# Three bank pairs for the keys, one bank for all transposes, and x loads in another order

## The edit

The values get seven products ahead of the first key instead of five, and the other 13 are spread evenly over the 20 key steps. The keys use three pairs of banks in turn (0, 4, 2), and `turn` follows three steps behind its product instead of two. The values have banks 5 and 6 while they run ahead, and bank 6 alone later. The transposes of x and those of the keys share bank 7, so each waits until the other has been copied out. Tile 7 of x is loaded from GpSimd's queue, behind the key weights, and tile 6 ahead of them; in the later part, the second loads of x stand six places behind the output product instead of two in SyncE's order. The banks of the last query products and of the first gates are exchanged to fit.

```diff
-    NXP = 7
+    NXP = 8
...
-        return (2, 0, 6, 4)[(m - NE) % 4] if m >= NE else 4 if m == 19 else 2 * (m % 2)
+        return (2, 0, 4, 6)[(m - NE) % 4] if m >= NE else (0, 4, 2)[m % 3]
+
+    def value_bank(e):
+        return 5 + e % 2 if e < LEAD else 6
...
-    LEAD = 5
-    FRONT = {e: e + LEAD for e in range(10)}
-    FRONT.update({11: 15, 13: 16, 15: 17, 17: 18, 19: 19})
+    LEAD = 7
+    FRONT = {}
+    for e in range(NE):
+        if (NE - LEAD) * (e + 1) // NE > len(FRONT):
+            FRONT[e] = LEAD + len(FRONT)
+    XSTEP = {FRONT[e] + 1: e for e in FRONT}
...
+    X2_AT = {STEPS.index(("X", t, 1)) + 6: t + 4 for t in range(NT - 4)}
...
         def x_turn(e):
...
-            pT = bankbf(4)
+            if XSTEP.get(e, 0) >= 4:
+                PE.wait_ge(s_turn, XSTEP[e] - 3)
+            pT = bankbf(7)
...
         def k_group(e):
...
-            if e == 19:
-                PE.wait_ge(s_hT, NE)
-            elif e >= 2:
-                PE.wait_ge(s_qn, e - 1)
+            if e == 1:
+                PE.wait_ge(s_vev, LEAD - 1)
+            elif e >= 3:
+                PE.wait_ge(s_qn, e - 2)
...
         def turn(m):
-            pT = bankbf(5)
+            pT = bankbf(7)
             PE.wait_ge(s_qn, m + 1)
+            PE.wait_ge(s_hT, min(max(FRONT[e] for e in FRONT if e <= m + 3) + 2, NE))
...
             if e in FRONT:
                 if FRONT[e] + 1 < NE:
                     x_turn(FRONT[e] + 1)
                 v_group(FRONT[e])
-            if e >= 2:
-                turn(e - 2)
+            if e >= 3:
+                turn(e - 3)
             k_group(e)
...
+        load_x(6)
         load_w("kA")
-        load_x(6)
+        x_rstd(2)
+        load_x(7)
         load_w("kvB")
-        x_rstd(2)
         x_rstd(3)
...
-        x_load(7)
         for e in range(LEAD):
             v_store(e)
             x_load(e + 8)
...
-            if i in H2_AT and H2_AT[i] + 4 < NT:
-                x2_load(H2_AT[i] + 4)
             if kind == "Y":
                 if 8 * a + b + 6 < 32:
                     gate_load(8 * a + b + 6)
             elif kind == "X" and b == 1:
                 x2_store(a)
+            if i in X2_AT:
+                x2_load(X2_AT[i])
```

More of the change, by code:

```diff
@@ L296, in build_program @@
     GATE_AT = {n: [m // 8 for m in GMM_AT[n] if m % 8 == 7] for n in range(NA + NB)}
-    LEAD = 5
-    FRONT = {e: e + LEAD for e in range(10)}
-    FRONT.update({11: 15, 13: 16, 15: 17, 17: 18, 19: 19})
+    LEAD = 7
[4 more added lines that the diff above has]
+    XSTEP = {FRONT[e] + 1: e for e in FRONT}
+    assert len(FRONT) == NE - LEAD and all(e <= FRONT[e] for e in FRONT)
     def gate_bank(g):
-        return 2 + g if g < 2 else 6 + g % 2
+        return 2 + g if g < 4 else 6 + g % 2
     NG = 8
@@ L345, in v_group @@
                 PE.wait_ge(s_w["vA"], 16)
-            if e >= 2:
+            if e >= LEAD:
+                PE.wait_ge(s_vev, e)
+            elif e >= 2:
                 PE.wait_ge(s_vev, e - 1)
-            project(e, "vA", bank(6 + e % 2)).then_inc(s_vmm, 1)
+            project(e, "vA", bank(value_bank(e))).then_inc(s_vmm, 1)
         def k_group(e):
@@ L383, in q_group @@
             elif tt == 2:
+                PE.wait_ge(s_qn, 20)
+            elif tt == 3:
                 PE.wait_ge(s_vev, NE)
-            elif tt == 3:
-                PE.wait_ge(s_qn, 20)
                 PE.wait_ge(s_turn, 20)
@@ L424, in values_A @@
             if j < 2:
-                PE.wait_ge(s_qn, 36)
+                PE.wait_ge(s_tanh, 3 + j)
                 PE.wait_ge(s_zero, 1)
@@ L457, in gate_product @@
                     PE.wait_ge(s_wg[q % 4], 16 * (q // 4 + 1))
-                if g < 4:
-                    PE.wait_ge(s_qn, 35 if g >= 2 else 33)
+                if g < 6:
+                    PE.wait_ge(s_qn, (33, 35, 36)[g // 2])
                 else:
@@ L602, in pe_program @@
             q_group(tt)
-            if tt < 2:
-                turn(NE - 2 + tt)
+            if tt < 3:
+                turn(NE - 3 + tt)
         for g in range(3):
@@ L682, in h_copy @@
             DVE.tensor_copy(out=dst[:, :, c0:c0 + 128],
-                            in_=bankbf(4).rearrange("p (a t) -> p a t", a=8)).then_inc(s_hT, 1)
+                            in_=bankbf(7).rearrange("p (a t) -> p a t", a=8)).then_inc(s_hT, 1)
         def reduce(m):
@@ L898, in v_copy @@
                 ACT.wait_ge(s_vst[i], 16 * (e // NV))
-            ACT.activation(out=vst[i][:, :, 0:64], in_=bank(6 + e % 2).rearrange("p (h d) -> p h d", d=64),
+            ACT.activation(out=vst[i][:, :, 0:64], in_=bank(value_bank(e)).rearrange("p (h d) -> p h d", d=64),
                            func=AF.Copy).then_inc(s_vev, 1)
@@ L1012, in act_program @@
                 v_copy(FRONT[e])
-            if e >= 2:
-                turned(e - 2)
+            if e >= 3:
+                turned(e - 3)
             if e in FRONT and FRONT[e] + 4 < NE:
@@ L1019, in act_program @@
             square(NE + tt)
-            if tt < 2:
-                turned(NE - 2 + tt)
+            if tt < 3:
+                turned(NE - 3 + tt)
             if 1 <= tt <= 10:
```

## What the kernel has to compute

```python
h = rms_norm(x, norm_mix)
q_a, k_a, v_a, q_b, k_b, v_b, g_a, g_b = split(h @ w_in)      # widths 512,512,512,512,128,128,1024,1024
q_a, k_a = rms_norm(q_a per head), rms_norm(k_a per head)     # heads of 64
o_a = neighbourhood_attention(q_a, k_a, v_a, rpb)             # 8 x 16 window on a grid 64 wide
q_b, k_b = rms_norm(q_b per head), rms_norm(k_b per head)
o_b = sliding_window_attention(q_b, k_b, v_b, sink, t5)       # +-128 tokens
y = sigmoid(g_a) * (o_a @ w_branch_a) + sigmoid(g_b) * (o_b @ w_branch_b)
x = x + y @ w_out
h = rms_norm(x, norm_ffn)
x = x + (silu(h @ w_gate) * (h @ w_up)) @ w_down
```

## Where the time went without the edit

| | before |
|---|---|
| time, median of 3 runs | 969.51 us (966.55 to 1024.32) |
| the profiled execution: its time, its span | 971.16 us, 970.1 us |
| spans of the 8 cores | 959.1 to 970.1 us |
| TensorE busy | 936.8 us (97% of the span) |
| VectorE, ScalarE, GpSimd busy | 392.4, 332.6, 255.3 us |
| share of TensorE in the chain of work that ended last | 81% |
| TensorE busy in 20 to 60 us, in 60 to 100 us, in 100 to 140 us | 33.63, 37.44, 37.16 us |
| TensorE busy in 345 to 500 us | 149.47 of 155 us |

### One profiled run, no edit

The page is one execution under the profiler, slowest core; times in us unless marked ns, Lnnn a source line. Parts: engine busy times, 40 slices in busy tenths (PEclk is TensorE's granted clock), DMA queues, the critical chain, the costliest instruction groups (busy, mean ns, idle before and its releaser), DMA issues.

```text
span 970.1 us, 16483 instructions; the slowest of 8 cores (959.1 to 970.1 us)
## 1 busy us (share of the span) xinstructions
PE 936.8 (97%) x5686; PEld 447.6 (46%) x5686; DVE 392.4 (40%) x602; ACT 332.6 (34%) x540; POOL 255.3 (26%) x310
## 2 busy tenths in 40 slices
PE   4899899999999999999899999999999999999998
PEld 2465554445554445444344444444444444444443
DVE  3466448666655555786554211111111111111111
ACT  3366446477777786022232210011100111011100
POOL 5276658833322232744421500000000000000000
PEclk9799999999999999999999999999999999999999
DMA  9966545378636962786779991300022000310012
GB/s 196 230 160 128 91 102 114 77 154 181 161 83 126 211 144 82 174 207 204 211 201 223 171 152 44 123 7 1 1 87 87 1 1 1 118 56 0 1 45 86
DMA packets 62978, 107.78 MB, mean 111 GB/s; under 512 B 21937, under 2 KB 37809, under 8 KB 62514
## 3 DMA queue, kind: packets, MB, share of 16 engines
q1 hardware_dynamic: 50514, 69.89, 23.5%
q0 software_dynamic: 12384, 36.84, 23.2%
HBM read 107.84 MB, written 27.83 MB: 140 GB/s over the span
## 4 chain that ended last, share of the span: by engine, by line
PE 81%; DMA 9%; POOL 3%; DVE 3%; issue 2%; ACT 1%; SPq 0%; DVEq 0%; POOLq 0%; ACTq 0%
PE ps L572 31%; PE ps L666 16%; PE ps L462 12%; PE ps L339 9%; DMA out<-xt 5%; POOL rstd L1096 3%; DMA xt<-xe 3%; PE ps L542 3%; PE ps L414 2%; PE ps L438 2%; PE ps L479 2%; DMA gl<-gts 1%; PE ps L495 1%; PE ps L526 1%; DVE ssq L690 1%
## 5 line engine op out<-in xcount | busy, mean ns | idle before, releaser
L572 PE MATMUL ps<-hT,WGU 128*128 128x512 bf16 x1408 | 306.0, 379 | 0.0
L572 PEld LDWEIGHTS ps<-hT,WGU 128*128 128x128 bf16 x1408 | 137.6, 98 | 165.2
L1003 ACT ACTIVATE sgb<-ps 128x512 f32<-128x512 f32 x88 | 52.6, 597 | 359.6 <-PE ps L572 359.6
L806 DVE TENSOR_TENSOR uT<-ps,sgb 128x512 bf16<-128x512 f32 x88 | 60.8, 691 | 248.1 <-ACT sgb L1003 248.1
L666 PE MATMUL ps<-WD,uT 128*128 128x512 bf16 x704 | 152.6, 379 | 0.0
L462 PE MATMUL ps<-hT,wgr 128*128 128x512 bf16 x512 | 133.0, 382 | 0.4 <-DVE qq L705 0.4
L666 PEld LDWEIGHTS ps<-WD,uT 128*128 128x128 bf16 x704 | 68.9, 98 | 83.1
L1096 POOL TENSOR_TENSOR rstd<-ssq,mhalf 128x10 f32<-128x10 f32 (+2 forms) x36 | 94.4, 2623 | 40.1 <-DVE ssq L690 40.1
L1111 POOL TENSOR_SCALAR sg<-th 128x512 bf16<-128x512 f32 x64 | 41.0, 644 | 133.8 <-ACT th L952 86.2
L879 DVE TENSOR_TENSOR x2t<-ps,x2t 128x1024 f32<-128x1024 f32 x16 | 19.6, 1225 | 131.8 <-PE ps L666 131.8
L462 PEld LDWEIGHTS ps<-hT,wgr 128*128 128x128 bf16 x512 | 39.5, 97 | 51.8 <-issue 19.3
(11 more groups left out here) (104 smaller groups left out, 943.8 us busy)
## 6 DMA issues: line engine op xcount, KB each, us to landing
xt<-xe SPq DMA_DIRECT2D x29, 512.0 KB, 6.1
WGU<-w_gu POOLq DMA_DIRECT2D x22, 512.0 KB, 8.7
gts<-sg SPq DMA_DIRECT2D x64, 128.0 KB, 3.1
gl<-gts SPq DMA_DIRECT2D x32, 256.0 KB, 5.8
out<-xt SPq DMA_DIRECT2D x16, 512.0 KB, 7.7
x2t<-out SPq DMA_DIRECT2D x16, 512.0 KB, 3.7
out<-x2t SPq DMA_DIRECT2D x16, 512.0 KB, 2.7
WD<-w_dn POOLq DMA_DIRECT2D x22, 256.0 KB, 19.3
```

The lines of the kernel that those rows point to most:

```text
L572: ins = PE.matmul(bank(2 * s + half), lhsT=WGU[j][:, half, c, :], rhs=hT[:, c, u * 512:(u + 1) * 512], start=(c == 0), stop=(c == 7))
L806: DVE.tensor_tensor(out=uT[j][:], in0=bank(2 * s + 1), in1=sgb[s][:], op=ALU.mult).then_inc(s_u, 1)
L1003: ACT.activation(out=sgb[s][:], in_=bank(2 * s), func=AF.Silu).then_inc(s_silu, 1)
```

## A guess before measuring

It took a new TensorE-VectorE loop to bound the key stage, with TensorE-bound later stages carrying the delay: 20 us plus 4.4 us, less part of 5.4 us and a few us for x loads, giving 992 us, between 975 and 1006.

## Timing with the edit

The kernel now needs 2.2% more time.

The changed kernel takes 989.76 us (median of 5 runs, 988.26 to 992.02) against 969.51 us before. The ratio is 1.022, with a 95% interval of 1.020 to 1.024: slower. The ratio compares fast runs only; the 1024.32 us in the table of before is a slow one, 6% above the fastest of the same kernel.

A forecast was written before the change was run, and what follows sets the result against it.

The forecast's parts named there:

- The new loop: Key stage: key transposes wait for VectorE's copy of the same step's x transposes; 6.8 us a step against 5.05.
- eleven steps at 1.8 us: Key stage: eleven steps have both transposes, each about 1.8 us longer, 20 us in all.
- Values ahead: Before the first key: two value products with their x transposes move ahead, 2.17 us each, 4.4 us no longer hidden.
- What stood against it: Savings set against the loss: part of 5.4 us of key-stage waits, and a few us in later x loads.
- waits on the normalised keys: Key stage: part of these waits, 5.4 us before the change, was counted as a saving.
- later x loads: Later x loads may save a few us.
- The strongest way to the other side: Key stage: if VectorE runs early enough for the copy to finish behind the value product, these waits go; 962 us.

## Looking back

### Why the prediction was right

The forecast was 992 us, between 975 and 1006, and slower; the measured time is 989.76 us.

**The main cause.** Putting the transposes of x and of the keys into one bank made TensorE's key transposes wait for VectorE's copy of the x transposes of the same step: 24.2 us of waits that weren't there before. With this alone put into the kernel before, it took 990.8 us instead of 968.86; with the bank still shared but the key transposes ahead of the x transposes, the changed kernel took 962.58 us.

**The length of the loop.** The new loop goes from VectorE's scaling of the next h and its copy of the x transposes to the key transposes, the key product, its squares and their reduction, behind which VectorE scales again. The forecast summed scaling and copy (1.9 us) and key transposes to the end of the reduction (4.9 us) to 6.8 us, against 5.05 us for a step before; the trace has 6.94 us where one step with an x tile follows another. With VectorE's copy put ahead of the scaling, the step was 1.19 us shorter and the kernel took 973.71 us, 16 us less.

**A longer round that the forecast left out.** Five of the eleven steps with both transposes follow such a step. The other six come behind a step without an x tile, and there the reduction stands behind VectorE's normalising, which waits for GpSimd's power. Four such pairs of steps took 10.91 us each against 9.2 us before, so 1.7 us more. The forecast had 1.8 us for all eleven, from the shorter round; that it fits the pairs too is luck.

**How much in all.** The forecast was eleven steps at 1.8 us, 20 us. From the key transposes of the fourth key step to those of the nineteenth the changed kernel takes 93.0 us (57.07 to 150.09). The same steps before took 70.8 us (55.82 to 126.65), so these 15 steps hold all of the 22.2 us that the key stage lost. In ten of them the key transposes wait for the copy. Three of the ten had the clock fall in them and took about 8.6 us instead of 6.94, 5 us together that the forecast did not have. The other 17 us are the loop's, against 18 us by the forecast for ten steps; the eleventh, the first of all, cost 0.4 us.

**Values ahead.** Two value products more ahead of the first key were to cost 4.4 us. Only one more goes ahead: the kernel before already works off six in front of its first key product (five, and that of the first key step), the changed kernel seven. On the slowest cores the first key product started 0.8 us later (42.35 against 41.53 us), so the term was mis-sized. But the slowest core before was late there, at a granted clock of 0.79 from 20 us to its first key, against 0.95 in the changed kernel. Over the eight cores the first key product started at 37.8 to 41.5 us before and at 39.3 to 43.2 us after; the medians, 38.7 and 41.6 us, are 2.8 us apart, near the 2.2 us that the forecast gave to one product.

**What stood against it.** The waits on the normalised keys (5.4 us) did vanish, but this saved nothing of its own, since TensorE now waited longer at the same place for the copy. The later x loads, "a few us" in the forecast, are worth 5.5 us alone in the kernel before (963.34 against 968.86 us), because its slowest core lost 7.5 us in the output stage. In the changed kernel the delay shrinks there from 24.7 to 19.6 us.

**Not foreseen.** In the query stage one product waits 1.68 us for the last key transposes to be copied out of the shared bank. That the forecast came within 3 us of the measured time is in part luck: it lacked this wait and the 5 us of the clock, and on the slowest core it had 3.6 us too much for the values.

**The strongest way to the other side** was that the copy would finish behind the value product; it did not, because VectorE's order puts the reduction of the last keys ahead of it. With TensorE's order changed so that this no longer matters, the kernel took 962.58 us, near the 962 us that was named for that case; the later x loads have their part in it.

### What to carry to other kernels

Before two uses share a buffer, write the new wait down and follow it through the in-order queues of all engines: if it closes a loop, add up one round of it and compare that with the step. Here a shared bank cost 20 us in the changed kernel and 22 us alone, because one user waited for the other within the same step; the same sharing with the two uses in the other order left 1.1 us of waits. Look at steps of every kind: where a step without an x tile came between, the round was another and longer one. More lead does not loosen a loop that runs through an engine whose order has not changed: a step took 6.94 us with two bank pairs and transposes two steps behind, and the same with three of each. And before a stage is priced by the slowest core of each kernel, look at all cores: by the slowest the first key came 0.8 us later, by the median 2.8 us.

### What the hardware showed that was not expected

GpSimd's power of 128x10 values took 2.80 us where it began 0.3 us behind VectorE's scaling of h (94.24 and 93.95 us), and ended 1.8 us behind the end of the scaling. With the copy put ahead, it began 0.3 us before the scaling (85.64 and 85.95 us) and took 1.95 us, while the scaling kept its 1.27 us. With no scaling beside it, it took 1.96 us (from 90.27 us in the changed kernel). The Trainium skill says in "SBUF — State Buffer", section "Who interferes with whom", that an instruction of VectorE with two inputs in SBUF contends with one of GpSimd that reads SBUF, and that the pair of ports that they share is an exclusive lock. The first order agrees (2.80 against 1.95 us). In the second, the scaling did not wait for the end of the power at 87.59 us, so for that order the measurement differs from a lock held to the end. GpSimd's spans in the profile are rough, so this is one reading and not a proof.

On the slowest core of the changed kernel the granted clock fell behind three waits of TensorE of 2.74 to 2.82 us, to a mean of 0.62 or 0.63 over 4.5 us, and stayed at 1.00 behind two others of 2.82 us. Each fall lengthened the step by 1.6 to 1.7 us. With the shared bank alone in the kernel before it fell behind one of three waits of 2.70 to 2.91 us. With VectorE's copy ahead of its scaling, and so no wait on the copy longer than 1.6 us, it stayed at 1.00 from 60 to 140 us. What decides whether it falls behind such a wait is not shown.
